# Shift 2 summed by blocks of 512 columns, partly inside the prelude, and scale 2 wholly on the vector engine, in a Fourier-mix and feed-forward block

## The chip, the cores and the metric

The kernel runs on one core of one Trainium2 chip. The metric is the device time of one execution in microseconds, the median of several executions.

## The reference

One transformer layer with a Fourier mixer. `w_ada` is 2048 x 12288, `w_ffn_in` 2048 x 8192, `x` 512 x 2048, all float32.

```python
def _modulate(x, g, shift, scale):
    return _rmsnorm(x, g) * (1 + scale) + shift

mod_x = (silu(c) @ w_ada + b_ada)[:, None, :]
sh1, sc1, ga1, sh2, sc2, ga2 = jnp.split(mod_x, 6, axis=-1)
hx = _modulate(x, g_norm_mix, sh1, sc1)
hg = hx.reshape(b, n, 4, d // 4)
ox = jnp.fft.fftn(hg, axes=(1, 3), norm='ortho').real.reshape(b, n, d) @ fno_w_out
x = x + ga1 * ox
x = x + ga2 * (jnp.square(jax.nn.relu(_modulate(x, g_norm_ffn, sh2, sc2) @ w_ffn_in)) @ w_ffn_out)
return _rmsnorm(x, g_final)
```

## The kernel before

Each sixth of `silu(c) @ w_ada` is sixteen units of 128 rows x 2048 columns (1 MB each). A unit is loaded into one of four raw buffers, and DVE multiplies it by one value of silu(c) per partition and adds it to a sum (`gemv`); a few units go through PE instead (`gemv_rows`). The sum over the partitions comes at the end, through PE (`add_share`, `turn_rows`). The Fourier transform is followed by the mix stage: sixteen units of the mixer's output weights, for each of which DVE forms sums and differences (`mix_sums`) that PE multiplies, with the units of gate 1, shift 2 and scale 2 on DVE in between; the last five units of scale 2 are on PE in and after the last mix unit. Then comes the prelude, the first chunk of the feed-forward layer: for each of sixteen tiles of 128 channels PE turns the tokens (`turn_tokens`), ACT scales and shifts them (`hmod`) and takes the high part, DVE takes the low part (`acts`), and PE multiplies with the weights, which ACT and DVE split in the same way (`up_high`, `up_low`). All matmuls of the feed-forward layer are three products of such high and low parts. Fifteen periods with both feed-forward layers follow, bound by PE, with gate 2 in between.

Of the kernel before, what the change touches and what calls it, by code (L numbers as in the profile page):

```python
# [9 lines left out]
def fourier_ffn_block(nc, x, c, w_ada, vectors, bias_rows, g_final, w_mix, w_mix_first, w_ffn_in, w_ffn_out,  # L10
# [10 lines left out]
    P = 128  # L21
# [28 lines left out]
    SHIFT1_BY_DVE = (2, 3, 6, 7, 10, 11)  # L50
    LATE = 5
    SHARE = 4
# [7 lines left out]
    mix_units = [(d, q) for d in range(DB) for q in range(GROUPS)]  # L60
    others = [("ada", j, k) for j in (GATE1, SHIFT2, SCALE2) for k in range(DT)]
    between = [3] + [2] + [3] * 11 + [2] + [3] + [LATE]
    assert sum(between) == len(others)
    runs, mix_after = [], []
    for i, w in enumerate(mix_units):
        runs.append(others[:between[i]])
        others = others[between[i]:]

        mix_after.append(len(units) - SHIFT_LAST * (i == 0))
        units += [("up", 0)] * (i == len(mix_units) - 1) + runs[-1]  # L70
    up_units = [("up", q) for q in range(DT // UK)]
# [15 lines left out]
    MODS1 = 5  # L87
    MODS_READY = MODS1 + 3
    units += up_units[1:]
    UNROLLED = 4  # L90
    GATE2_AT = (9, HS, HS + 3, HS + 6)
    LATER = len(units)
# [12 lines left out]
    pe_order += [("ada", SHIFT1, k) for k in range(DT) if k not in SHIFT1_BY_DVE]  # L105
    pe_order += [("ada", SCALE2, k) for k in range(DT - LATE, DT)]
    ada_order = [w for w in units if w[0] == "ada" and w not in pe_order]
# [18 lines left out]
    def prelude_slot(m):  # L126

        return (m + (2 if m < 2 else 3)) % SLOTS

# [37 lines left out]
    with ExitStack() as ctx:  # L167
# [76 lines left out]
        shift32 = place("shift32", [P, DT, 32], F32, at_silu32)  # L244
        silu_late = small("silu_late", [P, LATE, 32])
        nyquist = small("nyquist", [P, DT])
# [34 lines left out]
        spec_sum, spec_done = sem("spec_sum"), sem("spec_done")  # L281
        gemv_step = sem("gemv_step")
        col_sum = sem("col_sum")
        gemv_pe = sem("gemv_pe")
# [52 lines left out]
        def _(sp):  # L337
            def unit_source(w, chunk):
                if w[0] == "seq":
                    return seq_table.rearrange("(t p) n -> p t n", p=P)  # L340
                if w[0] == "cos":
                    return cos_table.rearrange("(t p) n -> p t n", p=P)
                if w[0] == "sin":
                    return sin_table.rearrange("(t p) n -> p t n", p=P)
                if w[0] == "ada":
                    return ada_v[:, w[2], w[1] * D:(w[1] + 1) * D]
                if w[0] == "up":
                    return up_v[:, UK * w[1]:UK * (w[1] + 1), bass.ds(chunk * CH, CH)]
                first = w[1] * COLS + (HALF_D if w[0] == "right" else 0)
                return down_v[:, bass.ds(chunk * HT, HT), first:first + COLS]  # L350

            def consumed(w):

                if w in pe_order:
                    return gemv_pe, pe_order.index(w) + 1
                if w[0] == "ada":
                    return gemv_step, ada_order.index(w) + 1
# [70 lines left out]
        def _(pool):  # L428
            pool.dma_start(w0[:, :], w_mix_first).then_inc(w0_in, 16)

            for i in range(2):
                if i == 0:
                    pool.wait_ge(shift_added, 1)
                else:
                    pool.wait_ge(col_sum, 3)
                nc.gpsimd.memset(acc_a[:, :], 0.0).then_inc(acc_zero, 1)
# [11 lines left out]

            pool.wait_ge(col_sum, 4)
            pool.dma_start(gfin[:, :], g_final.to_broadcast([P, D])).then_inc(gfin_in, 16)  # L450
# [3 lines left out]
        def _(act):  # L454
# [42 lines left out]
            def rows_of(i):  # L497
# [9 lines left out]
                if i >= 1:  # L507
                    act.wait_ge(rows_turned, i)
                width = FT * P if i == 2 else COLS
                nc.scalar.activation((rows if i < 3 else rows_late)[:, 0:width],  # L510
                                     banks[:, (4, 5, 5, 3, 1)[i], 0:width], ACT.Copy)\
                    .then_inc(rows_out, 1)
# [70 lines left out]
            def up_high(m):  # L583

                u = position[("up", m // 2)]
                act.wait_ge(raw_full[u % RAW], filled[u])
                act.wait_ge(w_used, MU - 1 if m < 2 else MU if m in (2, 5) else MU + m - 2)
                nc.scalar.activation(stp[:, prelude_slot(m), 0, :, :],
# [4 lines left out]
            up_high(1)  # L593
            rows_of(3)
            act.wait_ge(x_updated, DB - 1)
# [9 lines left out]
            nc.scalar.activation(rms[:, 1, :], mean[:, 1, :], ACT.Sqrt).then_inc(rms_done, 1)  # L605
            rows_of(4)

            act.wait_ge(mod_step, MODS_READY)
            for k in range(DT):
                if k % 2 == 1 and k // 2 + 2 < UPS:  # L610
                    up_high(k // 2 + 2)
                act.wait_ge(h2_turned, k + 1)
                if k >= 2:
                    act.wait_ge(h2_lo, k - 1)
                nc.scalar.activation(hmod[:, k % 2, :], banks[:, 4 + k % 4, :], ACT.Identity,
                                     scale=mods[:, SCALE2, k:k + 1],
# [107 lines left out]
            last_high(1)  # L724
            act.wait_ge(col_sum, 4)
            nc.scalar.activation(gate[:, :].rearrange("p (a n) -> p a n", a=DB),
# [26 lines left out]
        def _(dve):  # L753
# [16 lines left out]
            dve.wait_ge(silu_step, 3)  # L770
            nc.vector.tensor_copy(silu_late[:, :, :], silu[:, DT - LATE:].unsqueeze(2).to_broadcast([P, LATE, 32]))
            nc.vector.tensor_copy(silu32[:, :, :], silu[:, :].unsqueeze(2).to_broadcast([P, DT, 32]))\
# [15 lines left out]
            def gemv(j, k):  # L788
# [9 lines left out]
                if k == 0:  # L798
                    if j == SHIFT2:
                        dve.wait_ge(chan_sum, 2 * GROUPS)  # L800
                    elif j in (SCALE2, GATE2):
                        dve.wait_ge(col_sum, {SCALE2: 1, GATE2: 3}[j])
                    if j in (GATE1, GATE2):
# [167 lines left out]
            def update_pairs():  # L971
# [4 lines left out]
                for tt in range(2):  # L976
                    if tt == 0:
                        dve.wait_ge(pair_sum, 1)
                    else:
# [13 lines left out]
                                            ALU.add).then_inc(pair_updated, 1)  # L993

            def run_gemvs(n, first=0, last=DT):
                for _, j, k in runs[n][first:last]:
                    gemv(j, k)

# [24 lines left out]

            up_low(0)
            up_low(1)
            update_pairs()
# [6 lines left out]
            dve.wait_ge(rows_turned, 4)  # L1033
            turned_rows(SHIFT2, 0)
            dve.wait_ge(rows_turned, 5)
            turned_rows(SCALE2, 2)
# [3 lines left out]
            for k in range(DT):  # L1040
                if k % 2 == 1 and k // 2 + 2 < UPS:
                    up_low(k // 2 + 2)
                dve.wait_ge(h2_hi, k + 1)
                nc.vector.tensor_tensor(acts[:, k, 1, :], hmod[:, k % 2, :], acts[:, k, 0, :].bitcast(F32),
                                        ALU.subtract).then_inc(h2_lo, 1)

            def hidden_square(chunk):
# [220 lines left out]
        def _(pe):  # L1268
# [12 lines left out]
            def gemv_rows(j, k):  # L1281


                u = position[("ada", j, k)]
                bank, first = {SCALE1: (4, SHARE - 1), SHIFT1: (5, 0), SCALE2: (1, DT - LATE)}[j]
                silus = silu_late[:, k - DT + LATE, :] if j == SCALE2 else silu32[:, k, :]
                pe.wait_ge(raw_full[u % RAW], filled[u])
# [159 lines left out]

            def late_step(i):
                if i == 1:
                    pe.wait_ge(gemv_step, SCALE1_STEPS + SHIFT1_STEPS + 2 * DT)  # L1450
                    add_share(3, acc_b, True).then_inc(col_sum, 1)
                elif i == 3:
                    turn_rows(3, 0)
                gemv_rows(SCALE2, DT - LATE + i - 1)

            for n, (d, q) in enumerate(mix_units):
# [31 lines left out]
                else:  # L1488
                    even_part(n, 0)
                    late_step(1)  # L1490
                    odd_part(n, 0)
                    row_part(n).then_inc(pair_sum, 1)
                    late_step(2)
                    even_part(n, 1)
                    late_step(3)
                    mm = odd_part(n, 1)
                mm.then_inc(w_used, 1)

            def turn_tokens(k):

                if k >= 4:
                    pe.wait_ge(hmod_done, k - 3)
                for t in range(TT):
                    mm = nc.tensor.matmul(banks[:, 4 + k % 4, P * t:P * (t + 1)],  # L1504
                                          xres[:, t, P * k:P * (k + 1)], diag[:, t, :], start=(t == 0), stop=True,
# [3 lines left out]

            LEAD = 3  # L1510
            gemv_rows(SCALE2, DT - 2)
            gemv_rows(SCALE2, DT - 1)
            pe.wait_ge(gemv_step, SCALE1_STEPS + SHIFT1_STEPS + 3 * DT - LATE)
            add_share(1, acc_a).then_inc(col_sum, 1)
            pe.wait_ge(diag_ready, 1)
            turn_tokens(0)
            turn_rows(4, 2)
            for k in range(1, LEAD):
                turn_tokens(k)

            def up_step(slot, m, first):

                for kk in range(2):
                    k = 2 * m + kk
                    if first:
                        if k + LEAD < DT:
                            turn_tokens(k + LEAD)
# [73 lines left out]
            pe.wait_ge(h_relu, 2 * CHUNKS)  # L1601
            pe.wait_ge(gemv_step, SCALE1_STEPS + SHIFT1_STEPS + 4 * DT - LATE)
            row_sums(acc_a, 0)
# [87 lines left out]
```

## Time and profile before

| | before |
|---|---|
| median of 3 runs | 1662.5 us (1661.98 to 1663.88) |
| profiled execution, its own time | 1665.92 us |
| its span | 1664.1 us |
| PE busy | 1605.1 us (96%) |
| DVE busy | 1265.8 us (76%) |
| ACT busy | 551.4 us (33%) |
| mean granted clock of PE | 0.989 |
| read from HBM | 263.64 MB |

Busy time is the time in which an engine runs instructions; the shares are over the whole span, in which the stages have different limits. The span is that of the instructions in the trace. Line numbers are those of the kernel before.

### The profile page before, as it was taken

The page shows a single profiled execution, that of the slowest core. Times are in us where ns is not written, and L with a number is a line of the kernel's source. Part 1 is how long each engine was busy: PE and PEld are TensorE (multiplying, and loading weights), DVE is VectorE, ACT ScalarE, POOL GpSimd, SP SyncE. Part 2 cuts the span into 40 slices and gives each one's busy share as a digit, 9 for nine tenths or more (in the row PEclk, how much of TensorE's full clock was granted, in tenths as well). Part 3 has the DMA queues.
Part 4 walks back from the last instruction along what each step waited for, and adds up shares of the span by engine and source line. Part 5 has one row for each costly group of instructions (what it writes and reads, how often), then busy time and mean ns, then how long its engine had stood idle before and what let it go on. Part 6 is the DMA issues. An engine that isn't in the chain of part 4 may idle for free.

```text
span 1664.1 us, 18341 instructions
## 1 busy us (share of the span) xinstructions
PE 1605.1 (96%) x6989; PEld 1232.4 (74%) x6989; DVE 1265.8 (76%) x1152; ACT 551.4 (33%) x678; POOL 16.8 (1%) x30
## 2 busy tenths in 40 slices
PE   6899989899999999999999999999999999999995
PEld 5663333588888888888888888888888888888874
DVE  6739998448888888886868686777777777777777
ACT  5410002353233333333333333333333333333333
POOL 0000000100000000000000000000000000000000
PEclk9999999999999999999999999999999999999998
DMA  9999998713535344332323333333333323232342
GB/s 354 365 391 357 413 350 347 286 51 109 195 117 187 129 174 139 139 127 81 122 94 108 101 101 101 101 101 101 101 102 100 113 89 126 76 126 77 126 177 102
DMA packets 94923, 272.65 MB, mean 164 GB/s; under 512 B 4332, under 2 KB 5660, under 8 KB 80924
## 3 DMA queue, kind: packets, MB, share of 16 engines
q1 hardware_dynamic: 91616, 249.91, 41.9%
q0 software_dynamic: 3120, 22.07, 3.7%
q8 instruction: 30, 0.49, 0.1%
q14 instruction: 13, 0.11, 0.0%
q10 hardware_dynamic: 144, 0.07, 0.0%
HBM read 263.64 MB, written 8.39 MB: 163 GB/s over the span
## 4 chain that ended last, share of the span: by engine, by line
PE 81%; DVE 13%; DMA 3%; issue 2%; ACT 1%; SPq 0%; ACTq 0%; DVEq 0%
PE banks L1271 15%; PE banks L1272 15%; PE banks L1273 15%; PE banks L1571 11%; PE banks L1573 11%; PE banks L1575 11%; DVE acc_a L811 4%; DVE acc_b L811 2%; DVE mixw L909 1%; DMA raw<-in_w_ada 1%; PE banks L1504 1%; PE banks L1289 1%; DMA gate_w<-in_w_ada 1%; DMA raw<-in_w_ffn_out 0%; DMA xres<-in_x 0%
## 5 line engine op out<-in xcount | busy, mean ns | idle before, releaser
L1101 DVE TENSOR_TENSOR stp<-raw,stp 128x1024 fp32r<-128x1024 f32 x330 | 402.3, 1223 | 156.6 <-ACT stp L668 153.7
L668 ACT ACTIVATE stp<-raw 128x1024 fp32r<-128x1024 f32 x330 | 343.2, 1054 | 524.0 <-PE banks L1273 234.0
L1271 PE MATMUL banks<-acts,stp 128*128 128x512 f32 x1024 | 399.6, 390 | 0.0
L1272 PE MATMUL banks<-acts,stp 128*128 128x512 f32 x1024 | 398.4, 389 | 0.0
L1273 PE MATMUL banks<-acts,stp 128*128 128x512 f32 x1024 | 398.4, 389 | 0.0
L1571 PE MATMUL banks<-stp,hid 128*128 128x512 f32 x840 | 326.9, 389 | 0.1
L1573 PE MATMUL banks<-stp,hid 128*128 128x512 f32 x840 | 326.8, 389 | 0.0
L1575 PE MATMUL banks<-stp,hid 128*128 128x512 f32 x840 | 326.8, 389 | 0.0
L1122 DVE TENSOR_TENSOR dacc<-dacc,banks 128x1024 f32<-128x1024 f32 x202 | 245.6, 1216 | 14.3 <-PE banks L1575 14.3
L1273 PEld LDWEIGHTS banks<-acts,stp 128*128 128x128 f32 x1024 | 192.2, 188 | 39.9
L1271 PEld LDWEIGHTS banks<-acts,stp 128*128 128x128 f32 x1024 | 192.2, 188 | 39.8 <-DVE stp L1101 0.4
L1272 PEld LDWEIGHTS banks<-acts,stp 128*128 128x128 f32 x1024 | 192.3, 188 | 39.5
L1571 PEld LDWEIGHTS banks<-stp,hid 128*128 128x128 f32 x840 | 157.7, 188 | 33.2 <-DVE stp L1101 0.5
L1575 PEld LDWEIGHTS banks<-stp,hid 128*128 128x128 f32 x840 | 157.7, 188 | 32.7
L1573 PEld LDWEIGHTS banks<-stp,hid 128*128 128x128 f32 x840 | 157.6, 188 | 32.7
L811 DVE SCALAR_TENSOR_TENSOR acc_a<-raw,silu,acc_a 128x2048 f32<-128x2048 f32 x31 | 72.8, 2349 | 13.2 <-DMA raw<-in_w_ada 6.5
L646 ACT ACTIVATE hid<-hsum 128x512 fp32r<-128x512 f32 x45 | 28.5, 633 | 138.1 <-DVE hsum L1064 93.6
L1403 PE MATMUL banks<-mixw,fe 128*128 128x512 f32 x128 | 64.7, 629 | 8.6 <-DVE mixw L912 7.5
L1414 PE MATMUL banks<-mixw,fd 128*128 128x512 f32 x128 | 61.7, 606 | 0.0
L1077 DVE TENSOR_TENSOR raw<-raw 128x1024 f32<-128x1024 f32 x30 | 36.7, 1223 | 32.6 <-DMA raw<-in_w_ffn_out 32.6
L1052 DVE TENSOR_TENSOR sq<-sq 128x1024 f32<-128x1024 f32 x32 | 37.8, 1222 | 30.4 <-ACT sq L634 30.4
L646 ACT ACTIVATE hid<-sq 128x512 fp32r<-128x512 f32 x60 | 37.4, 624 | 68.9 <-DVE sq L1061 62.4
(181 smaller groups left out, 1219.7 us busy)
## 6 DMA issues: line engine op xcount, KB each, us to landing
raw<-in_w_ada SPq DMA_DIRECT2D x80, 1024.0 KB, 7.9
raw<-in_w_ffn_in SPq DMA_DIRECT2D x64, 1024.0 KB, 6.3
raw<-in_w_ffn_out SPq DMA_DIRECT2D x64, 1024.0 KB, 5.1
mixw<-in_w_mix SPq DMA_DIRECT2D x16, 1024.0 KB, 9.9
gate_w<-in_w_ada POOLq DMA_DIRECT2D x16, 1024.0 KB, 5.3
xres<-in_x SPq DMA_DIRECT2D x4, 1024.0 KB, 9.3
xmix_d<-xres POOLq DMA_DIRECT2D x4, 1024.0 KB, 11.1
xmix<-xmix_d SPq DMA_DIRECT2D x4, 1024.0 KB, 7.9
```

The lines of the kernel that those rows point to most:

```text
L646: nc.scalar.activation(hid[:, a, :, 0, :], quarters[a], ACT.Copy).then_inc(h_hi, 1)
L668: nc.scalar.activation(stp[:, slot, 0, :, :], source.rearrange("p (a n) -> p a n", a=2), ACT.Copy).then_inc(w_hi, 1)
L811: ins = nc.vector.scalar_tensor_tensor(acc[:, :], source, silu[:, k:k + 1], acc[:, :], ALU.mult, ALU.add)
L1101: nc.vector.tensor_tensor(stp[:, slot, 1, :, :], source.rearrange("p (a n) -> p a n", a=2), stp[:, slot, 0, :, :].bitcast(F32), ALU.subtra ...
L1122: nc.vector.tensor_tensor(dst, dst, banks[:, b:b + 2, :], ALU.add).then_inc(d_read, 1)
L1271: nc.tensor.matmul(bank, w_hi_ap, m_hi, start=first, stop=False)
L1272: nc.tensor.matmul(bank, w_hi_ap, m_lo, start=False, stop=False)
L1273: return nc.tensor.matmul(bank, w_lo_ap, m_hi, start=False, stop=last)
L1403: mm = nc.tensor.matmul(bank, fe[:, 2 * q + i, tok], mixw[n % MIX_SLOTS][:, i, :], start=(q == 0 and i == 0), stop=False, skip_group_check ...
L1571: nc.tensor.matmul(banks[:, b + tt, :], hid[:, q, kk, 0, tok], stp[:, slot, 0, kk, :], start=(kk == 0 and q not in (2, 3, 6)), stop=False, ...
L1573: nc.tensor.matmul(banks[:, b + tt, :], hid[:, q, kk, 0, tok], stp[:, slot, 1, kk, :], start=False, stop=False, skip_group_check=True)
L1575: mm = nc.tensor.matmul(banks[:, b + tt, :], hid[:, q, kk, 1, tok], stp[:, slot, 0, kk, :], start=False, stop=kk == HALF_T - 1, skip_group ...
```

## The change

Shift 2 is no longer summed in units of 128 rows x 2048 columns, but in units of 512 rows x 512 columns: for each block of 512 columns four units, and in each unit four dependent products over 512 columns. Seven of the sixteen units come in the mix stage, behind scale 2, and nine in the prelude, one behind each of the first nine tiles. The sum of a block over the partitions is four matmuls with one column of ones each (`shift2_sums`), and DVE adds the bias block by block (`shift2_mods`), for which ACT waits at every fourth tile. The eleven scale 2 units that were on DVE become sixteen, and PE does none in the last mix unit or behind it. The first two feed-forward weight units are loaded and split before the last mix unit ends. The turned tokens use three PSUM banks in place of four, so PE runs two tiles ahead and not three.

```diff
SHIFT1_BY_DVE = (2, 3, 6, 7, 10, 11)
-    LATE = 5
     SHARE = 4
...
     mix_units = [(d, q) for d in range(DB) for q in range(GROUPS)]
-    others = [("ada", j, k) for j in (GATE1, SHIFT2, SCALE2) for k in range(DT)]
-    between = [3] + [2] + [3] * 11 + [2] + [3] + [LATE]
+    early_shift2 = 7
+    shift2 = [("shift2", b, q) for b in range(DB) for q in range(DT // UK)]
+    others = [("ada", j, k) for j in (GATE1, SCALE2) for k in range(DT)]
+    others += shift2[:early_shift2]
+    between = [3, 2, 3, 3, 3, 2] + [3] * 5 + [2] * 4 + [0]
     assert sum(between) == len(others)
...
         mix_after.append(len(units) - SHIFT_LAST * (i == 0))
-        units += [("up", 0)] * (i == len(mix_units) - 1) + runs[-1]
+        units += [("up", 0), ("up", 1)] * (i == len(mix_units) - 1) + runs[-1]
     up_units = [("up", q) for q in range(DT // UK)]
...
     MODS1 = 5
-    MODS_READY = MODS1 + 3
-    units += up_units[1:]
+    MODS_READY = MODS1 + 2
+    units += shift2[early_shift2:10] + [("up", 2)] + shift2[10:14] + [("up", 3)] + shift2[14:]
     UNROLLED = 4
+    TURNS = 3
     GATE2_AT = (9, HS, HS + 3, HS + 6)
...
     pe_order += [("ada", SHIFT1, k) for k in range(DT) if k not in SHIFT1_BY_DVE]
-    pe_order += [("ada", SCALE2, k) for k in range(DT - LATE, DT)]
     ada_order = [w for w in units if w[0] == "ada" and w not in pe_order]
...
-        return (m + (2 if m < 2 else 3)) % SLOTS
+        return (m + 3) % SLOTS
...
         shift32 = place("shift32", [P, DT, 32], F32, at_silu32)
-        silu_late = small("silu_late", [P, LATE, 32])
         nyquist = small("nyquist", [P, DT])
...
         gemv_step = sem("gemv_step")
+        col_step, shift2_sum = sem("col_step"), sem("shift2_sum")
         col_sum = sem("col_sum")
...
                     return ada_v[:, w[2], w[1] * D:(w[1] + 1) * D]
+                if w[0] == "shift2":
+                    first = SHIFT2 * D + COLS * w[1]
+                    return ada_v[:, UK * w[2]:UK * (w[2] + 1), first:first + COLS]
                 if w[0] == "up":
...
                     return gemv_pe, pe_order.index(w) + 1
+                if w[0] == "shift2":
+                    return col_step, UK * (shift2.index(w) + 1)
                 if w[0] == "ada":
...
                 else:
-                    pool.wait_ge(col_sum, 3)
+                    pool.wait_ge(col_sum, 2)
                 nc.gpsimd.memset(acc_a[:, :], 0.0).then_inc(acc_zero, 1)
...
-            pool.wait_ge(col_sum, 4)
+            pool.wait_ge(col_sum, 3)
             pool.dma_start(gfin[:, :], g_final.to_broadcast([P, D])).then_inc(gfin_in, 16)
...
                 nc.scalar.activation((rows if i < 3 else rows_late)[:, 0:width],
-                                     banks[:, (4, 5, 5, 3, 1)[i], 0:width], ACT.Copy)\
+                                     banks[:, (4, 5, 5, 1)[i], 0:width], ACT.Copy)\
                     .then_inc(rows_out, 1)
...
                 act.wait_ge(raw_full[u % RAW], filled[u])
-                act.wait_ge(w_used, MU - 1 if m < 2 else MU if m in (2, 5) else MU + m - 2)
+                act.wait_ge(w_used, MU - 2 if m < 4 else MU + m - 3)
                 nc.scalar.activation(stp[:, prelude_slot(m), 0, :, :],
...
             up_high(1)
-            rows_of(3)
+            up_high(2)
+            up_high(3)
             act.wait_ge(x_updated, DB - 1)
...
             nc.scalar.activation(rms[:, 1, :], mean[:, 1, :], ACT.Sqrt).then_inc(rms_done, 1)
-            rows_of(4)
+            rows_of(3)
...
             for k in range(DT):
-                if k % 2 == 1 and k // 2 + 2 < UPS:
-                    up_high(k // 2 + 2)
+                if k % 2 == 1 and 4 <= k // 2 + 3 < UPS:
+                    up_high(k // 2 + 3)
+                if k % UK == 0:
+                    act.wait_ge(mod_step, MODS_READY + k // UK + 1)
                 act.wait_ge(h2_turned, k + 1)
...
                     act.wait_ge(h2_lo, k - 1)
-                nc.scalar.activation(hmod[:, k % 2, :], banks[:, 4 + k % 4, :], ACT.Identity,
+                nc.scalar.activation(hmod[:, k % 2, :], banks[:, 4 + k % TURNS, :], ACT.Identity,
                                      scale=mods[:, SCALE2, k:k + 1],
...
             last_high(1)
-            act.wait_ge(col_sum, 4)
+            act.wait_ge(col_sum, 3)
             nc.scalar.activation(gate[:, :].rearrange("p (a n) -> p a n", a=DB),
...
             dve.wait_ge(silu_step, 3)
-            nc.vector.tensor_copy(silu_late[:, :, :], silu[:, DT - LATE:].unsqueeze(2).to_broadcast([P, LATE, 32]))
             nc.vector.tensor_copy(silu32[:, :, :], silu[:, :].unsqueeze(2).to_broadcast([P, DT, 32]))\
...
                     elif j in (SCALE2, GATE2):
-                        dve.wait_ge(col_sum, {SCALE2: 1, GATE2: 3}[j])
+                        dve.wait_ge(col_sum, {SCALE2: 1, GATE2: 2}[j])
                     if j in (GATE1, GATE2):
...
+            def shift2_unit(w):
+
+                u = position[w]
+                _, b, q = w
+                acc = acc_b[:, COLS * b:COLS * (b + 1)]
+                dve.wait_ge(raw_full[u % RAW], filled[u])
+                for i in range(UK):
+                    k = UK * q + i
+                    source = raw[:, u % RAW, COLS * i:COLS * (i + 1)]
+                    if k == 0:
+                        nc.vector.tensor_scalar(acc, source, silu[:, 0:1], None, ALU.mult).then_inc(col_step, 1)
+                    else:
+                        dve.wait_ge(col_step, DT * b + k)
+                        nc.vector.scalar_tensor_tensor(acc, source, silu[:, k:k + 1], acc,
+                                                       ALU.mult, ALU.add).then_inc(col_step, 1)
+
+            def shift2_mods(b):
+
+                dve.wait_ge(shift2_sum, b + 1)
+                tiles = slice(UK * b, UK * (b + 1))
+                nc.vector.tensor_tensor(mods[:, SHIFT2, tiles], banks[:, 7, tiles],
+                                        vec_t[:, SHIFT2 * DT + UK * b:SHIFT2 * DT + UK * (b + 1)],
+                                        ALU.add).then_inc(mod_step, 1)
+
             def run_gemvs(n, first=0, last=DT):
-                for _, j, k in runs[n][first:last]:
-                    gemv(j, k)
+                for w in runs[n][first:last]:
+                    if w[0] == "shift2":
+                        shift2_unit(w)
+                    else:
+                        gemv(w[1], w[2])
...
-            up_low(0)
-            up_low(1)
+            for m in range(4):
+                up_low(m)
             update_pairs()
...
             dve.wait_ge(rows_turned, 4)
-            turned_rows(SHIFT2, 0)
-            dve.wait_ge(rows_turned, 5)
             turned_rows(SCALE2, 2)
...
             for k in range(DT):
-                if k % 2 == 1 and k // 2 + 2 < UPS:
-                    up_low(k // 2 + 2)
+                if k % 2 == 1 and 4 <= k // 2 + 3 < UPS:
+                    up_low(k // 2 + 3)
+                if k % UK == 0:
+                    shift2_mods(k // UK)
                 dve.wait_ge(h2_hi, k + 1)
...
                                         ALU.subtract).then_inc(h2_lo, 1)
+                if early_shift2 + k < len(shift2):
+                    shift2_unit(shift2[early_shift2 + k])
...
                 u = position[("ada", j, k)]
-                bank, first = {SCALE1: (4, SHARE - 1), SHIFT1: (5, 0), SCALE2: (1, DT - LATE)}[j]
-                silus = silu_late[:, k - DT + LATE, :] if j == SCALE2 else silu32[:, k, :]
+                bank, first = {SCALE1: (4, SHARE - 1), SHIFT1: (5, 0)}[j]
+                silus = silu32[:, k, :]
                 pe.wait_ge(raw_full[u % RAW], filled[u])
...
-            def late_step(i):
-                if i == 1:
-                    pe.wait_ge(gemv_step, SCALE1_STEPS + SHIFT1_STEPS + 2 * DT)
-                    add_share(3, acc_b, True).then_inc(col_sum, 1)
-                elif i == 3:
-                    turn_rows(3, 0)
-                gemv_rows(SCALE2, DT - LATE + i - 1)
-
             for n, (d, q) in enumerate(mix_units):
...
                     even_part(n, 0)
-                    late_step(1)
                     odd_part(n, 0)
                     row_part(n).then_inc(pair_sum, 1)
-                    late_step(2)
                     even_part(n, 1)
-                    late_step(3)
                     mm = odd_part(n, 1)
...
-                if k >= 4:
-                    pe.wait_ge(hmod_done, k - 3)
+                if k >= TURNS:
+                    pe.wait_ge(hmod_done, k - TURNS + 1)
                 for t in range(TT):
-                    mm = nc.tensor.matmul(banks[:, 4 + k % 4, P * t:P * (t + 1)],
+                    mm = nc.tensor.matmul(banks[:, 4 + k % TURNS, P * t:P * (t + 1)],
                                           xres[:, t, P * k:P * (k + 1)], diag[:, t, :], start=(t == 0), stop=True,
...
-            LEAD = 3
-            gemv_rows(SCALE2, DT - 2)
-            gemv_rows(SCALE2, DT - 1)
-            pe.wait_ge(gemv_step, SCALE1_STEPS + SHIFT1_STEPS + 3 * DT - LATE)
-            add_share(1, acc_a).then_inc(col_sum, 1)
+            def shift2_sums(b):
+
+                pe.wait_ge(col_step, DT * (b + 1))
+                for k in range(UK * b, UK * (b + 1)):
+                    mm = nc.tensor.matmul(banks[:, 7, k:k + 1], acc_b[:, P * k:P * (k + 1)], ones[:, 0:1],
+                                          start=True, stop=True, skip_group_check=True)
+                mm.then_inc(shift2_sum, 1)
+
+            LEAD = TURNS - 1
+            pe.wait_ge(gemv_step, SCALE1_STEPS + SHIFT1_STEPS + 2 * DT)
+            add_share(1, acc_a, True).then_inc(col_sum, 1)
             pe.wait_ge(diag_ready, 1)
             turn_tokens(0)
-            turn_rows(4, 2)
+            turn_rows(3, 2)
+            shift2_sums(0)
             for k in range(1, LEAD):
...
                     if first:
+                        if k % UK == UK - LEAD and k + LEAD < DT:
+                            shift2_sums((k + LEAD) // UK)
                         if k + LEAD < DT:
...
             pe.wait_ge(h_relu, 2 * CHUNKS)
-            pe.wait_ge(gemv_step, SCALE1_STEPS + SHIFT1_STEPS + 4 * DT - LATE)
+            pe.wait_ge(gemv_step, SCALE1_STEPS + SHIFT1_STEPS + 3 * DT)
             row_sums(acc_a, 0)
...
```

## Rows read from the trace of the kernel before

**Rows 1.** DVE's groups by shape, 60 to 378 us: busy us, mean ns.

```profile
L811 DVE SCALAR_TENSOR_TENSOR acc_b<-raw,silu,acc_b 128x2048 f32<-128x2048 f32 x15 | 35.2, 2348 | 1.0
...
L882 DVE SCALAR_TENSOR_TENSOR modp<-spec,mods,modp 128x512 fp32r<-128x512 f32 x16 | 10.9, 747 | 1.5 <-ACT modp L519 1.5
...
L1019 DVE TENSOR_TENSOR stp<-raw,stp 128x1024 fp32r<-128x1024 f32 x8 | 9.7, 1224 | 21.2 <-ACT stp L588 21.2
```

**Rows 2.** The chain of waits of the last mix unit, 284.9 to 302.0 us, by line.

```profile
by line: PE banks L1403 22.6%; PE banks L1414 22.5%; PE banks L1289 16.7%; PE banks L1406 12.3%; PE banks L1424 10.6%; PE banks L1297 5.8%; PE banks L1427 5.5%; ACT gated L601 3.5%; PE banks L1305 3.4%; issue 0.9%
```

**Rows 3.** The timeline of the prelude: start us, us, engine, line, instruction.

```profile
322.22 1.05 PE L1504 MATMUL banks<-diag,xres 128*128 128x128 f32 x8
...
323.44 0.76 ACT L615 ACTIVATE hmod<-banks,mods 128x512 f32<-128x512 f32 x1
...
324.90 0.69 DVE L1044 TENSOR_TENSOR acts<-hmod,acts 128x512 fp32r<-128x512 f32 x1
...
325.85 1.05 PE L1504 MATMUL banks<-diag,xres 128*128 128x128 f32 x8
```

## Prediction

> Where the change acts, two engines set the end in turn: DVE through the mix stage (148 to 285 us), PE from the last mix unit on.
>
> Mix stage. One vector product over 2048 columns costs DVE 2.35 us [rows 1], 2.45 from start to start in the chain of waits. Sixteen of shift 2 leave (38.1 us, the first being a cheap plain multiply), five of scale 2 come over from PE (12.3 us), and seven blocked units arrive. A product over 512 columns took 0.747 us [rows 1]; with a small gap I take 0.77, so 3.15 for a unit of four, and 21.4 for seven. Sum: 4.4 us less DVE.
>
> Last mix unit. PE loses its late work: lines 1289, 1297 and 1305 are 25.9% of 17.1 us, 4.4 us, all on the chain [rows 2]. Saved so far: 8.8 us.
>
> Prelude. PE takes a tile of tokens every 3.63 us (322.22 to 325.85) [rows 3]. DVE must now do, for nine tiles, 0.69 for the low part, 3.15 for the unit, and on four of them 1.22 for the weights [rows 1, 3]. From the first low part to the tenth that is 39.7 us against PE's 32.7: 7 us later. Besides, at tiles 4 and 8 the shift of the next block is ready only when DVE reaches the tile, and ACT then needs 1.46 us before DVE can go on [rows 3]: 3 us. The start, the shorter lead and the column sums add about 1.6 us. Cost: 11.6 us.
>
> Net: 2.8 us slower, rounded up to 3 for a late shift 2 transfer, so 1665.5 us.
>
> The strongest way to the other side: if a dependent 512-column product has no gap and DVE's starts run ahead, the unit costs 2.9 us, mix saves 6.2 and the prelude loses 9, and the time ends at 1660.5 us.
>
> Predicted: 1665.5 us, range 1659 to 1671; chances 0.25 faster, 0.29 same, 0.46 slower.

## The result and the profile after

PE is the matrix engine, DVE the vector engine, ACT the scalar engine; the granted clock is the share of full speed at which PE was allowed to run.

The changed kernel takes 1675.79 us (median of 4 runs, 1672.13 to 1676.58) against 1662.65 us before (median of 4): slower, by a ratio of 1.0074, 95% interval 1.0062 to 1.0087, or 12.3 us by that ratio (the medians are 13.1 us apart). The forecast was 1665.5 us with a range of 1659 to 1671. The two profiled executions lie 10.4 us apart (spans 1674.5 and 1664.1 us). What comes ahead of the mix stage ends 1.1 us earlier in this trace of the changed kernel, but in the six traces of this case it ends anywhere between 127.4 and 133.5 us, so stages are compared below from their own starts.

| | before | after |
|---|---|---|
| span | 1664.1 us | 1674.5 us |
| PE busy | 1605.1 us | 1606.3 us |
| DVE busy | 1265.8 us | 1286.2 us |
| mean granted clock of PE | 0.989 | 0.986 |
| HBM read | 263.64 MB | 263.64 MB |

DVE's groups by shape in the changed kernel, 60 to 378 us, with the columns of [rows 1]:

```profile
L820 DVE SCALAR_TENSOR_TENSOR acc_a<-raw,silu,acc_a 128x2048 f32<-128x2048 f32 x36 | 84.6, 2349 | 14.6 <-DMA raw<-in_w_ada 7.4 <-DMA acc_a<-in_bias_rows 4.6 <-DVE acc_a L820 0.5
L1017 DVE SCALAR_TENSOR_TENSOR acc_b<-raw,silu,acc_b 128x512 f32<-128x512 f32 x60 | 45.0, 751 | 3.0 <-DMA raw<-in_w_ada 1.1
...
L1055 DVE TENSOR_TENSOR stp<-raw,stp 128x1024 fp32r<-128x1024 f32 x8 | 9.5, 1219 | 1.6 <-ACT stp L595 1.6
```

A product over 512 columns takes 0.751 us, so four take 3.0 us of DVE where one over 2048 columns takes 2.35. The Trainium skill, page "VectorE: DVE Perf Modes", section "The TRN2 errata — SBUF-src ops pay a fixed extra latency per instruction", gives (N+151)/0.96 ns for a float32 add of two tensors of N columns and says that many small tiles pay the fixed part each time. The trace agrees for the low parts of 512 columns (0.689 us measured, 0.691 by that rule); for these products with a scalar per partition, the measured 0.751 stands.

The late work of the last mix unit is gone. This is the header of the chain of waits of that unit in the changed kernel, 287.2 to 299.8 us (12.6 us, where [rows 2] stretched over 17.1); the three late lines have no successor in it:

```profile
by line: PE banks L1452 33.9%; PE banks L1441 28.8%; PE banks L1444 16.7%; PE banks L1462 14.3%; PE banks L1465 7.5%; ACT gated L609 4.8%; issue 0.2%
```

But DVE now stands still in the middle of the mix stage. The timeline of DVE in the changed kernel, start us, us, line, instruction, and in brackets the idle time before it with what ended it:

```profile
179.75 1.23 DVE L921 SCALAR_TENSOR_TENSOR mixw<-mixw 128x1024 f32<-128x1024 f32 x1
187.26 1.29 DVE L816 TENSOR_SCALAR acc_a<-raw,silu 128x2048 f32<-128x2048 f32 x1 [6.28 <-PE banks L1377]
```

Line 816 is the first product of scale 2, line 1377 the matmuls that sum gate 1 over the partitions out of the same tile, `acc_a`. PE runs them only behind an earlier part of its mix work:

```profile
183.62 3.60 PE L1377 MATMUL banks<-acc_a,ones 128*128 128x512 f32 x8
```

In the kernel before, shift 2 came between gate 1 and scale 2, in `acc_b`, and DVE went straight on:

```profile
177.34 1.29 DVE L807 TENSOR_SCALAR acc_b<-raw,silu 128x2048 f32<-128x2048 f32 x1
178.54 1.21 DVE L952 TENSOR_TENSOR gated<-gated,banks 128x1024 f32<-128x1024 f32 x1
```

Where the time went and came from, by events that both traces have (us; the mix stage starts with PE's first matmul of the mix weights, the prelude with the first turn of the tokens):

| stretch | before | after | difference |
|---|---|---|---|
| up to the start of the mix stage | 132.16 | 131.06 | -1.1 |
| to PE's start of the eleventh mix unit | 101.24 | 105.57 | +4.3 |
| from there to the first turn | 76.41 | 70.98 | -5.4 |
| to the turn behind the first tile's products | 8.78 | 11.44 | +2.7 |
| to the turn behind the eighth tile's | 25.4 | 32.9 | +7.5 |
| from there to the end | 1320.1 | 1322.6 | +2.5 |

So the mix stage, up to the first turn, saved 1.1 us, and the rest lost 12.6 (1354.3 against 1366.9). These are the first turns of both kernels, before and after, and PE's wait for DVE at the eighth tile of the changed kernel:

```profile
309.81 2.08 PE L1504 MATMUL banks<-diag,xres 128*128 128x128 f32 x8 [5.16 <-DVE diag L1029]
...
307.61 2.08 PE L1531 MATMUL banks<-diag,xres 128*128 128x128 f32 x8 [6.87 <-DVE diag L1065]
...
347.49 0.50 PE L1309 MATMUL banks<-acts,stp 128*128 128x512 f32 x1 [2.72 <-DVE acts L1080]
```

The prelude's timeline in the changed kernel, same columns as [rows 3], at the tiles in which DVE and ACT wait:

```profile
329.17 0.15 DVE L1024 TENSOR_TENSOR mods<-banks,vec_t 128x4 f32<-128x4 f32 x1
330.83 0.69 DVE L1080 TENSOR_TENSOR acts<-hmod,acts 128x512 fp32r<-128x512 f32 x1 [1.51 <-ACT acts L629]
331.44 3.11 DVE L1017 SCALAR_TENSOR_TENSOR acc_b<-raw,silu,acc_b 128x512 f32<-128x512 f32 x4
334.47 1.22 DVE L1055 TENSOR_TENSOR stp<-raw,stp 128x1024 fp32r<-128x1024 f32 x1
...
340.74 3.12 DVE L1017 SCALAR_TENSOR_TENSOR acc_b<-raw,silu,acc_b 128x512 f32<-128x512 f32 x4 [1.09 <-DMA raw<-in_w_ada]
345.42 1.23 DVE L1055 TENSOR_TENSOR stp<-raw,stp 128x1024 fp32r<-128x1024 f32 x1 [1.57 <-ACT stp L595]
...
352.04 0.69 DVE L1080 TENSOR_TENSOR acts<-hmod,acts 128x512 fp32r<-128x512 f32 x1 [1.51 <-ACT acts L629]
```

DVE waits 1.5 us for ACT at each of two tiles (the block's shift at 329.17 comes first, then ACT's two passes), and 2.7 us for late loads. The chain of waits of the changed kernel, start us, us, what, shows the load:

```profile
334.55 1.15 DVE stp L1055
335.71 0.37 SPq L374
336.08 0.04 issue
336.13 8.18 DMA raw<-in_w_ffn_in
...
345.29 0.77 ACT hmod L625
```

The load queue stands behind the buffer that the split at 334.55 frees; then four units go out in a row, the weights second, and the weights land after 8.18 us. The Trainium skill, page "SBUF — State Buffer", section "The DMA setup-cost knee", puts a transfer at about 2 us plus its bytes over 436 GB/s, which for two units of 1 MB in a row would be an estimate of 6.8 us; the trace shows 8.2, with four in flight.

### The profile page after: what moved, and what is told of

Same layout as the page of the kernel before. It is cut to its first block, busy times and chain, and to the rows that moved or that the text cites. A ratio compares the mean times of both kernels' runs of the same rounds, so it can differ in the third digit from the quotient of the medians.

```text
span 1674.5 us, 18354 instructions
## 1 busy us (share of the span) xinstructions
PE 1606.3 (96%) x6969; PEld 1237.8 (74%) x6969; DVE 1286.2 (77%) x1207; ACT 551.7 (33%) x677; POOL 16.8 (1%) x30
## 3 DMA queue, kind: packets, MB, share of 16 engines
HBM read 263.64 MB, written 8.39 MB: 162 GB/s over the span
## 4 chain that ended last, share of the span: by engine, by line
PE 87%; DVE 8%; DMA 2%; ACT 1%; issue 1%; SPq 0%; ACTq 0%; DVEq 0%
PE banks L1309 15%; PE banks L1310 15%; PE banks L1311 15%; PE banks L1609 11%; PE banks L1607 11%; PE banks L1611 11%; PE banks L1441 3%; PE banks L1452 3%; DVE acc_a L820 1%; DVE acc_b L1017 1%; PE banks L1462 1%; DMA raw<-in_w_ada 1%; PE banks L1327 1%; DMA raw<-in_w_ffn_in 0%; DVE xmix L1234 0%
## 5 line engine op out<-in xcount | busy, mean ns | idle before, releaser
L1310 PEld LDWEIGHTS banks<-acts,stp 128*128 128x128 f32 x1024 | 192.9, 188 | 39.7
L820 DVE SCALAR_TENSOR_TENSOR acc_a<-raw,silu,acc_a 128x2048 f32<-128x2048 f32 x36 | 84.6, 2349 | 14.6 <-DMA raw<-in_w_ada 7.4
L1441 PEld LDWEIGHTS banks<-mixw,fe 128*128 128x128 f32 x128 | 23.5, 198 | 51.0 <-issue 37.4
```

The lines of the kernel that those rows point to most:

```text
L820: ins = nc.vector.scalar_tensor_tensor(acc[:, :], source, silu[:, k:k + 1], acc[:, :], ALU.mult, ALU.add)
L1310: nc.tensor.matmul(bank, w_hi_ap, m_lo, start=False, stop=False)
L1441: mm = nc.tensor.matmul(bank, fe[:, 2 * q + i, tok], mixw[n % MIX_SLOTS][:, i, :], start=(q == 0 and i == 0), stop=False, skip_group_check ...
```

## The experiments

All four are edits of the changed kernel, timed together against 27 runs of the kernel before on the same chip (median 1663.48 us). The changed kernel itself was not timed again with them, so what an edit gave back is the difference of two ratios to the kernel before, by their intervals known to about 3 us either way.

**swap_sums.** The two accumulators change places: scale 2 is summed in `acc_b` and shift 2 in `acc_a`. The waits and the writing of the second bias row follow.

```diff
-                acc = {SCALE1: acc_s, SHIFT2: acc_b}.get(j, acc_a)
+                acc = {SCALE1: acc_s, SCALE2: acc_b}.get(j, acc_a)
...
-                acc = acc_b[:, COLS * b:COLS * (b + 1)]
+                acc = acc_a[:, COLS * b:COLS * (b + 1)]
...
                     if k == 0:
+                        if b == 0:
+                            dve.wait_ge(col_sum, 1)
...
-            add_share(1, acc_a, True).then_inc(col_sum, 1)
+            add_share(1, acc_b, True).then_inc(col_sum, 1)
```

> The changed kernel, but scale 2 is summed in the other accumulator (the one behind the hidden tiles), so it need not wait for PE to read the sum of gate 1, and shift 2 takes the accumulator of gate 1 from the eleventh mix unit on; the second bias row is written to it after the fourth block of shift 2 is read. All the work is done. Theory A (the mix stage saved 2.2 us and not 8.8 because DVE stood 6.3 us, from 181.0 to 187.3 us, for the row sums of gate 1): the gap is gone, DVE reaches the eleventh mix unit some 6.3 us earlier, and the end falls by 6 to 9 us, to 1667 to 1670 us (9 if PE's half clock in that unit goes too). Rival B (PE with its 8.9 us per mix unit bounds the stage whatever DVE does): the gap goes, but the time falls by at most 2 us, to 1674 or more.

Measured: 1666.76 us, ratio to the kernel before 1.0023 (1.0011 to 1.0035), 8.5 us under the changed kernel's ratio. DVE in its trace:

```profile
176.11 1.23 DVE L922 SCALAR_TENSOR_TENSOR mixw<-mixw 128x1024 f32<-128x1024 f32 x1
177.25 1.28 DVE L817 TENSOR_SCALAR acc_b<-raw,silu 128x2048 f32<-128x2048 f32 x1
178.64 4.81 DVE L821 SCALAR_TENSOR_TENSOR acc_b<-raw,silu,acc_b 128x2048 f32<-128x2048 f32 x2
```

The gap is gone, PE reaches the eleventh mix unit 99.2 us after the start of the stage (105.6 with the gap), and from the start of the stage to the first turn it is 169.5 us, against 176.6 with the gap and 177.7 in the kernel before. Theory A holds; rival B falls, as the time fell by more than 2 us and PE still waited for DVE at the eleventh unit:

```profile
226.63 3.54 PE L1444 MATMUL banks<-mixw,fe 128*128 128x512 f32 x4 [4.13 <-DVE mixw L922]
```

The wait there is 4.13 us in place of 7.57 (6.16 in the kernel before), and the eleventh unit then took 7.0 us at a granted clock of 0.82 over its first 9 us, in place of 8.2 us at 0.69 (8.1 us at 0.70 in the kernel before).

**thin_prelude.** The prelude's products cover 64 of 512 columns, but for the first of a block; the rest of them is left out.

```diff
+                    if cut and k > 0:
+                        acc, source = acc[:, 0:64], source[:, 0:64]
...
-                    shift2_unit(shift2[early_shift2 + k])
+                    shift2_unit(shift2[early_shift2 + k], True)
```

> The changed kernel with the prelude's products of shift 2 cut to 64 of 512 columns (all but the first of a block), so most of shift 2's products are left out there; loads, waits and order stay. Theory A (the prelude's loss of 10.4 us between the start of its first tile and the second layer is DVE's 27 us of products, two waits of ACT for the shift of a block at 1.7 us each, and the third weight unit, which lands 8.2 us after a load that waits for the split of the unit before): with the products gone the weight unit still comes late for tile 7, about 3 us, and the shorter lead and the column sums still cost 1.7; the time falls by 6 to 7 us, to about 1669. Rival B (the products alone cost the whole loss): it falls by 10 or more, to 1665 or less. Rival C (the loads and waits are the loss, the products hide behind PE): it falls by less than 3.

Measured: 1669.96 us, ratio 1.0042 (1.0029 to 1.0056), 5.3 us under the changed kernel's. That is a little less than the 6 to 7 us of theory A, and neither rival holds. From the first turn to the end it is 1361.3 us against 1366.9: 5.6 less, and still 7.0 over the kernel before. But 2.2 of the 5.6 lie in the first tile, which took 9.25 us at a granted clock of 0.83 in this trace, against 11.44 at 0.58; so the share of the products in the prelude's loss is read better from the two times with and without the gap (5.3 us here, 4.3 in the last experiment): somewhat over a third. The late loads are still there, as expected:

```profile
339.12 1.25 DVE L1019 SCALAR_TENSOR_TENSOR acc_b<-raw,silu,acc_b 128x64 f32<-128x64 f32 x4 [2.40 <-DMA raw<-in_w_ada]
343.82 1.23 DVE L1057 TENSOR_TENSOR stp<-raw,stp 128x1024 fp32r<-128x1024 f32 x1 [3.46 <-ACT stp L595]
...
345.89 0.50 PE L1311 MATMUL banks<-acts,stp 128*128 128x512 f32 x1 [1.68 <-DVE acts L1082]
```

**early_shift.** The bias of a block of shift 2 is added one tile earlier.

```diff
-                if k % UK == 0:
-                    shift2_mods(k // UK)
+                if k == 0:
+                    shift2_mods(0)
...
+                if k % UK == UK - 1 and k + 1 < DT:
+                    shift2_mods(k // UK + 1)
                 if early_shift2 + k < len(shift2):
```

> The changed kernel, but DVE adds the bias of blocks 1 to 3 of shift 2 one tile earlier, ahead of that tile's products, so ACT can scale and shift the next tile while DVE multiplies. All the work is done. Theory A (DVE stands 1.5 to 1.7 us at tiles 4 and 8 for ACT): both gaps go; but the late weight unit then holds tile 7 as long, so that of 3.3 us about 1.7 to 3.3 us show at the end, 1672.5 to 1674. Rival (the gaps are hidden by the late load or by PE): under 1 us.

Measured: 1670.34 us, ratio 1.0050 (1.0033 to 1.0066), 4.0 us under the changed kernel's. From the first turn to the end 1363.3 us, 3.6 less. That is more than the 1.7 to 3.3 us expected, though within the error of the difference. Both waits of DVE for the shift of a block (1.51 us each) are gone. The late loads are not: the shift 2 unit and the weights still came late, the weights by less (0.89 us ahead of the split in place of 1.57):

```profile
336.90 3.11 DVE L1017 SCALAR_TENSOR_TENSOR acc_b<-raw,silu,acc_b 128x512 f32<-128x512 f32 x4 [1.34 <-DMA raw<-in_w_ada]
...
340.90 1.23 DVE L1055 TENSOR_TENSOR stp<-raw,stp 128x1024 fp32r<-128x1024 f32 x1 [0.89 <-ACT stp L595]
```

DVE's waits add up to 3.5 us less, nearly all of the 3.6.

**swap_and_thin.** The edits of the first two together.

> Both edits together: scale 2 in the other accumulator, and the prelude's products of shift 2 cut to 64 of 512 columns (so most of shift 2's products in the prelude are left out). If the wait in the mix stage and the products in the prelude are separate losses (theory A), the two savings add: 12 to 16 us under the changed kernel, 1660 to 1664 us, about the time of the kernel before. If they share a bound (rival B), the sum is less than the larger of the two plus 2 us, 1667 or more.

Measured: 1663.55 us, ratio 0.9997 (0.9987 to 1.0007), 12.8 us under the changed kernel's, where the two alone sum to 13.8. The savings add, within the error of these differences: from the start of the mix stage to the first turn 170.2 us, from there to the end 1361.7. The wait in the mix stage and the products in the prelude are separate losses.

## Why the prediction was wrong

**The main cause of the outcome.** The kernel is 12.3 us slower because the work moved into the prelude costs 12.6 us from the first turn of the tokens on, and the mix stage, which was to pay for most of it, gave back only 1.1 us in the traces: DVE stood still there for 6.28 us, waiting for PE to read the sum of gate 1 out of the tile in which scale 2 was to be summed. With scale 2 and shift 2 in each other's tiles, that wait was gone and the kernel was 8.5 us faster. In the prelude, the first tiles need DVE longer than PE: DVE has the low part, 3.0 us of products and, on some tiles, the split of the weights, where PE takes 3.63 us a tile. With the prelude's products cut to an eighth, the kernel was 5.3 us faster; with the shift of each block added one tile earlier, 4.0 us faster. With the tiles exchanged and the products cut, it took 1663.55 us, as long as the kernel before.

**The direction was right.** Slower was the likelier side in the forecast, for the reason that the prelude costs more than the mix stage saves.

**The step that failed: 8.8 us saved up to the end of the last mix unit.** The forecast summed DVE's products (4.4 us less) and PE's late work (4.4 us less), and took both as saved. It left out that the change also puts scale 2 right behind gate 1, and that both are summed in one tile. DVE runs ahead of PE, so it stood 6.28 us, until PE had read gate 1's sum at 187.2 us. That ate the saving: 1.1 us was left. With scale 2 in the other tile, and only the waits and the bias row moved to suit, the kernel took 1666.76 us, 8.5 us less than the change as made by the ratios, and the stretch from the start of the mix stage to the first turn of the tokens was 8.2 us shorter than before the change. The wait could have been read from the diff. The measured 1666.76 us of that kernel lies inside the forecast range; the change as made does not.

That 8.2 comes so near to the forecast 8.8 is partly luck, as it is made up of other terms: 2.0 us up to the eleventh mix unit, 1.1 us from a faster eleventh unit (7.0 us, against 8.1 us before the change, with a granted clock of 0.82 and 0.70 over 9 us, behind a wait of PE of 4.13 and 6.16 us), 4.5 us of late work removed, and 0.6 us of small differences.

**PE's late work, 4.4 us: right.** The stretch from the eleventh mix unit to the first turn fell by 5.4 us; the last mix unit took 4.5 us less of it, 0.5 was a wait of PE for DVE ahead of that unit, and the remaining 0.4 is not assigned.

**DVE's saving of 4.4 us: partly right.** The forecast took DVE as the engine that sets the end up to the last mix unit (285 us). But from the eleventh unit on (233 us in the kernel before) PE ran without a gap up to the last one, where it stood 0.52 us, so what DVE saves in that part is worth no more than that. Even without DVE's 6.28 us of waiting, PE reached the eleventh unit only 2.0 us sooner than before the change.

**The prelude, 11.6 us: close, at 12.6, but by terms that offset each other.** From the first low part to the tenth the forecast was 39.7 us for DVE's work and 3 us for two waits for ACT; 43.0 us were measured. A unit was taken as 3.15 us and the low part as 0.69; together they measured 3.63 us from start to start, 0.2 less a tile, and less still at a unit with the first product of a block. The wait for ACT at two tiles was forecast as 1.46 us each and measured 1.51 of idle time each; adding the bias one tile earlier gave back 3.6 us from the first turn on. Two terms were too small. The late load was given 0.2 us; DVE waited 2.7 us, for a shift 2 unit (1.09) and for the third weight unit (1.57 through ACT), as the queue could go on only after a split of weights and the weights then took 8.18 us to land. The start, the shorter lead and the column sums were given 1.6 us together; the start alone took 2.7: PE had nothing to do for 6.9 us ahead of the first turn (5.2 before the change), the granted clock over the following 11 us was 0.58 (0.77 in 9 us before the change), and the column sums of the first block took 1.6 us of the chain there. The other 10.0 us show on PE as follows. Up to the eighth tile, 7.5 us: 3.6 of waits for DVE (0.84 and 2.72), 1.6 of column sums, 1.6 of matmuls at half clock behind the wait of 2.72 us, and 0.7 of small gaps. Behind the eighth tile, 2.5 us: one more wait for DVE (0.86), the last column sums (0.8), and 0.8 that no run separates; nor does any run separate the clock's share of the start.

The half clock at the eighth tile was worth nothing at the end. With the two sums exchanged it did not occur, PE waited 1.39 us longer for DVE at the next tile, and from the first turn to the end that kernel took 1366.7 us, against 1366.9 us: DVE set the pace there.

**The strongest way to the other side**, a cheaper 512-column product, did not come: the product took 0.751 us plus a gap of 0.03 to 0.04.

Three sums of the forecast are not quite those of its own terms: seven units of 3.15 us are 22.1 and not 21.4 us, unless the two cheap first products are counted; nine tiles and four splits are 39.4 and not 39.7; the way to the other side ends at 1660.9 and not 1660.5. None moves the forecast by a microsecond.

## What to carry to other kernels

When units of work change their order, list for each accumulator who reads it before it is written again: a new order can put two sums in one tile next to each other, and the engine that runs ahead then waits for the one behind (6.3 us here), which no sum of busy times shows. Work moved to an engine's idle time is free only tile by tile: here DVE was busy for only 12.0 of the prelude's first 36 us before the change, yet one unit a tile put it behind PE. Small scalars that another engine needs (the shift of a block) belong ahead of the long products, not behind them. Where loads go through one queue of buffers, a load that stands behind a late buffer delays all that follow, the weights as well.

## What the runs showed of the hardware

The longest waits of PE were followed by a lower granted clock, and the matmuls right behind them took about twice as long. After 7.57 us without work the next four mix matmuls of the changed kernel took 3.78 us in place of 1.91. Over the first 4 us from their start the granted clock was 0.50, which is the level of 1.2 GHz, and from 242.6 us on it was 1.00, 2.4 GHz:

```profile
236.63 3.78 PE L1441 MATMUL banks<-mixw,fe 128*128 128x512 f32 x4 [7.57 <-DVE mixw L921]
```

The kernel before shows the same at the same unit after 6.16 us (granted clock 0.70 over 9 us, against 0.69), so it is not a loss of the change there:

```profile
233.40 3.78 PE L1403 MATMUL banks<-mixw,fe 128*128 128x512 f32 x4 [6.16 <-DVE mixw L912]
```

Not every wait did this. In the prelude of the changed kernel the twelve matmuls of a tile took 4.45 us in place of 2.82 behind the wait of 2.72 us (granted clock 0.50 from 348 to 350 us), but with the two sums exchanged the same tile kept a granted clock of 1.00 behind a wait of 2.55 us.

After the same pause ahead of the prelude (6.87 and 6.88 us), the first tile took 9.25 us at a granted clock of 0.83 in one trace and 11.22 us at 0.59 in another, both with the prelude's products cut; the two kernels differ only in the tiles of scale 2 and shift 2. These are about 2 us of difference for which the runs show no cause in the program.
